# One weight region handed from stage to stage with early loads, and loads issued ahead of stores in the backward pass, in a two-layer diffusion backbone

### What is the reference?

```python
def swiglu(h, w_gate, w_up, w_down):
    return (jax.nn.silu(h @ w_gate) * (h @ w_up)) @ w_down

def ab_mixer(h, hc, w_in, w_out, ...):                       # layer 0
    p = h @ w_in                                             # 1024 x 2560
    a_out = chunk_token_mlp(p[..., :O_NA_Q], ...)
    b_out = neighbourhood_attention(q_l, k_l, v_l, k_c, v_c, rel_bias)
    y = jnp.concatenate([a_out, b_out], axis=-1) @ w_out
...
def cd_mixer(h, hc, w_in, w_out, ...):                       # layer 1
    f_l, q_l, k_l, v_l, g_l, a_l = _split_cd(h @ w_in)       # 1024 x 2080
    ...
    o_lf, _ = gla_chunked(ql, kl, vl, la_lf, s_f)
    o_lb, _ = gla_chunked(flip(ql), flip(kl), flip(vl), flip(la_lb), s_b)
    o_l = o_lf + flip(o_lb)
    y = jnp.concatenate([fourier_mix(f_l), gla_output(o_l, g_l, head_norm_w)], axis=-1) @ w_out
...
for i in range(DEPTH):
    mod = (silu_c @ ada_w[i] + ada_b[i])[:, None, :]
    sh_m, sc_m, g_m, sh_f, sc_f, g_f = jnp.split(mod, 6, axis=-1)
    h = modulate(rmsnorm(x, norm_mix_w[i]), sh_m, sc_m)
    ...
    x = x + g_m * y
    x = x + g_f * swiglu(modulate(rmsnorm(x, norm_ffn_w[i]), sh_f, sc_f), ffn_w_gate[i], ffn_w_up[i], ffn_w_down[i])
return rmsnorm(x, final_norm_w)
```

### What was edited?

One SBUF region R1 (128 x 20480 bf16, 5.2 MB) now lives through all seven stages. Each stage's weights are views of it, and the next stage's weights are loaded into it while the stage before still runs: `ab_w_in` at the start of the modulation stage, `ab_w_out` and rows 0 to 11 of the 22 row blocks of `ffn_wd` in the last tile of the mixer (and again for layer 1 in the Fourier stage), the q, k, v columns of `cd_w_in` in the last tile of layer 0's FFN, and the Fourier stage's input `FIN` at the start of the backward pass. The other ten row blocks of `ffn_wd` and the other columns of `cd_w_in` are still loaded in their own stages. In the backward pass the loads for a block are listed ahead of the store, and the store one to two steps later.

```diff
--- before.py
+++ after.py
@@ -91,6 +91,24 @@
     K.ident, K.ident_bf = mk("ident_f", [128, 128], F32), mk("ident_b", [128, 128], BF16)
     K.ones_bf, K.epsc = mk("ones_b", [128, 128], BF16), mk("epsc", [128, 1], F32)
     K.mods = [{k: mk("%s%d" % (k, l), [128, 8, 2], F32) for k in ("Am", "Bm", "Af", "Bf")} for l in range(2)]
+
+
+def wout_view(K):
+    return K.R1[:, 0:8192].rearrange("p (k n) -> p k n", k=8)
+
+
+def wd_view(K):
+    return K.R1[:, 8192:20480].rearrange("p (j n) -> p j n", j=12)
+
+
+def load_mixer_weights(K, e, l):
+
+    wv = K.inp["ab_w_out" if l == 0 else "cd_w_out"].rearrange("(kc p) n -> p kc n", p=128)
+    wdv = K.inp["ffn_wd"][l].rearrange("(j p) n -> p j n", p=128)
+    for kc in range(KC):
+        e.dma_start(out=wout_view(K)[:, kc, :], in_=wv[:, kc, :]).then_inc(*K.s_wo[l].dma())
+    for j in range(0, 12, 3):
+        e.dma_start(out=wd_view(K)[:, j:j + 3, :], in_=wdv[:, j:j + 3, :]).then_inc(*K.s_wd[l].dma())
 
 
 def phase_mod(K):
@@ -130,6 +148,8 @@
             e.dma_start(out=K.ident_bf[:, :], in_=K.inp["ident"]).then_inc(*s_idb.dma())
             e.memset(K.ones_bf[:, :], 1.0).then_inc(*s_ms.up())
             e.memset(K.epsc[:, :], EPS).then_inc(*s_ms.up())
+            for kc in range(KC):
+                e.dma_start(out=K.R1[:, kc * 2560:(kc + 1) * 2560], in_=K.inp["ab_w_in"][kc * 128:(kc + 1) * 128, :]).then_inc(*K.s_win[kc].dma())
             e.wait_ge(*s_ms.at(2))
             e.wait_ge(*s_idb.landed(1))
 
@@ -311,7 +331,7 @@
                 if it[0] == kind:
                     norm_at[it] = len([x for x in norm_at if x[0] == kind])
     with Phase(K) as p:
-        win = p.buf([128, 8, 2560], BF16)
+        win = K.R1[:, :].rearrange("p (k n) -> p k n", k=8)
         sguw, nwbc = p.buf([128, 4, 128], BF16), p.buf([128, 512], F32)
         grow, gbias, ones64 = p.buf([64, 512], F32), p.buf([64, 512], BF16), p.buf([64, 128], BF16)
         bhi, blo, ehi, elo = p.buf([128, 8, 640], BF16), p.buf([128, 8, 640], BF16), p.bufs(2, [128, 512], BF16), p.bufs(2, [128, 512], BF16)
@@ -326,7 +346,7 @@
         Ps, PTs = p.bufs(2, [128, 896], BF16), p.bufs(2, [128, 896], BF16)
         rsum, rinv = p.bufs(2, [128, 8], F32), p.buf([128, 8], F32)
         otk, oTs = p.bufs(2, [128, 512], BF16), p.bufs(2, [128, 4, 128], BF16)
-        s_w, s_sgw, s_nw, s_gb = p.ring("w", 8, True), p.sem("sgw", True), p.sem("nw"), p.ring("gb", 2)
+        s_sgw, s_nw, s_gb = p.sem("sgw", True), p.sem("nw"), p.ring("gb", 2)
         s_bi, s_be, s_x, s_cv = p.ring("bi", 2), p.ring("be", 2), p.ring("x", 4), p.sem("cv", True)
         s_bh, s_bl, s_eh, s_el = p.sem("bh"), p.sem("bl"), p.sem("eh"), p.sem("el")
         s_ini, s_hi, s_lo = p.sem("ini"), p.sem("hi"), p.sem("lo")
@@ -335,7 +355,6 @@
         s_mm, s_md, s_ma = p.sem("mm"), p.sem("md"), p.sem("ma")
         s_qk, s_max, s_exp, s_tp, s_pd, s_pv, s_ri, s_on = (p.sem(n) for n in ("qk", "max", "exp", "tp", "pd", "pv", "ri", "on"))
         s_os, s_as = p.ring("os", 2), p.sem("as")
-        wv = K.inp["ab_w_in"].rearrange("(kc p) n -> p kc n", p=128)
         ptp, ob = bank(K, 4).bitcast(BF16), bank(K, 5)
 
         def mb(m):
@@ -449,8 +468,6 @@
             e.memset(ones64[:, :], 1.0).then_inc(*s_ini.up())
             e.memset(qT[0][64:128, :, :], 0.0).then_inc(*s_ini.up())
             e.memset(qT[1][0:64, :, :], 0.0).then_inc(*s_ini.up())
-            for kc in range(KC):
-                e.dma_start(out=win[:, kc, :], in_=wv[:, kc, :]).then_inc(*s_w[kc].dma())
             e.dma_start(out=sguw[:, :, :], in_=K.inp["sguWT"]).then_inc(*s_sgw.dma())
             e.wait_ge(*s_ini.at(4))
             for h in range(8):
@@ -471,6 +488,8 @@
                 l, m, kc = n // 16, n // 8 % 2, n % 8
                 e.wait_ge(*s_qk.at(36 + 6 * n))
                 e.dma_start(out=K.WGb[l][m][kc * 128:(kc + 1) * 128, :], in_=K.inp[("ffn_wg", "ffn_wu")[m]][l][kc * 128:(kc + 1) * 128, :]).then_inc(*s_cv.dma())
+            e.wait_ge(*s_mm.at(info["U", 8, 3][1]))
+            load_mixer_weights(K, e, 0)
             edge_tables(range(16, 32))
             e.wait_ge(*s_cv.landed(32))
 
@@ -550,7 +569,7 @@
                         hT_ready(e, tau)
                         if tau == 0:
                             for kc in range(KC):
-                                e.wait_ge(*s_w[kc].landed(1))
+                                e.wait_ge(*K.s_win[kc].landed(1))
                     released(e, m - 2)
                     acc(e, mb(m)[:, :n], [win[:, kc, ci * 128:(ci + 1) * 128] for kc in range(KC)],
                         [hT[:, kc, :n] for kc in range(KC)]).then_inc(*s_mm.up())
@@ -847,14 +866,14 @@
                 sq_of["e", t, b] = len(sq_of)
     NR = 3
     with Phase(K) as p:
-        wout, wdr = p.buf([128, 8, 1024], BF16), p.buf([128, NJ, 1024], BF16)
+        wout, wda, wdb = wout_view(K), wd_view(K), p.buf([128, NJ - 12, 1024], BF16)
         xts, mx = p.bufs(2, [128, 4, 1024], F32), p.buf([128, 8, 512], BF16)
         h2s, aT = p.bufs(2, [128, 8, 512], BF16), p.buf([128, NJ, 512], BF16)
         wgs, wus, sgs = p.bufs(NR, [128, 8, 256], BF16), p.bufs(NR, [128, 8, 256], BF16), p.bufs(2, [128, 512], F32)
         gms, gfs = p.bufs(1 if last else 2, [128, 1024], F32), p.bufs(1 if last else 2, [128, 1024], F32)
         ods, hns, sqj = p.bufs(2, [128, 512], F32), p.bufs(4, [128, 1024], BF16), p.buf([128, 1024], BF16)
         sss, rss = p.bufs(2, [128, 4], F32), p.bufs(2, [128, 4], F32)
-        s_wo, s_wd, s_x, s_m = p.ring("wo", 8, True), p.ring("wd", NJ, True), p.ring("x", 8), p.sem("m")
+        s_wd, s_x, s_m = p.sem("wd", True), p.ring("x", 8), p.sem("m")
         s_wg, s_wu, s_g = p.ring("wg", NR), p.ring("wu", NR), p.ring("g", 4)
         s_om, s_or, s_xa, s_gm, s_um, s_sg, s_at = (p.sem(n) for n in ("om", "or", "xa", "gm", "um", "sg", "at"))
         s_sq, s_ln, s_rs, s_hn, s_tp, s_tv, s_ta = (p.sem(n) for n in ("sq", "ln", "rs", "hn", "tp", "tv", "ta"))
@@ -864,7 +883,6 @@
         else:
             hTo, s_ho = p.buf([128, 8, 512], BF16), p.sem("ho")
             A1, B1 = K.mods[1]["Am"], K.mods[1]["Bm"]
-        wv = K.inp["ab_w_out" if l == 0 else "cd_w_out"].rearrange("(kc p) n -> p kc n", p=128)
         wdv = K.inp["ffn_wd"][l].rearrange("(j p) n -> p j n", p=128)
         wgv = [K.WGb[l][m].rearrange("(kc p) n -> p kc n", p=128) for m in range(2)]
         tpb = K.PB[3][:, :].bitcast(BF16)
@@ -940,10 +958,14 @@
                 e.wait_ge(*s_st[s % 8].landed(s // 8 + 1))
 
         def gpsimd(e):
-            for kc in range(KC):
-                e.dma_start(out=wout[:, kc, :], in_=wv[:, kc, :]).then_inc(*s_wo[kc].dma())
-            for jj in range(NJ):
-                e.dma_start(out=wdr[:, jj, :], in_=wdv[:, jj, :]).then_inc(*s_wd[jj].dma())
+            for jj in range(0, NJ - 12, 2):
+                e.dma_start(out=wdb[:, jj:jj + 2, :], in_=wdv[:, jj + 12:jj + 14, :]).then_inc(*s_wd.dma())
+            if not last:
+                cdv = K.inp["cd_w_in"].rearrange("(kc p) n -> p kc n", p=128)
+                e.dma_start(out=K.wa[:, :, :], in_=cdv[:, :, 2048:2080]).then_inc(*K.s_wa.dma())
+                e.wait_ge(*s_om.at(OP[nt - 1, 2 * nbk[nt - 1] - 1] + 1))
+                for kc in range(KC):
+                    e.dma_start(out=wout[:, kc, :], in_=cdv[:, kc, 512:1536]).then_inc(*K.s_wq.dma())
 
         def tensor(e):
             def out_group(t, k):
@@ -952,8 +974,7 @@
                 if k == 0:
                     e.wait_ge(*s_m.landed(t + 1))
                 if t == 0 and k == 0:
-                    for kc in range(KC):
-                        e.wait_ge(*s_wo[kc].landed(1))
+                    e.wait_ge(*K.s_wo[l].landed(8))
                 if i >= 2:
                     e.wait_ge(*s_or.at(i - 1))
                 acc(e, od(i), [mx[:, kc, b * 128:(b + 1) * 128] for kc in range(KC)],
@@ -998,8 +1019,8 @@
                     if jj in F_AT and (t + 1, F_AT.index(jj)) in FP:
                         turn(FP[t + 1, F_AT.index(jj)])
                 if t == 0:
-                    for jj in range(NJ):
-                        e.wait_ge(*s_wd[jj].landed(1))
+                    e.wait_ge(*K.s_wd[l].landed(4))
+                    e.wait_ge(*s_wd.landed((NJ - 12) // 2))
                 for k in range(2 * nbk[t]):
                     b, h = divmod(k, 2)
                     i = DN[t, k]
@@ -1007,7 +1028,7 @@
                     for jj in range(NJ):
                         if k == 0 and jj in (0, NJ - 2, NJ - 1):
                             e.wait_ge(*s_at.at(NJ * t + max(jj + 1, NJ - 2)))
-                        r = e.matmul(od(i), lhsT=aT[:, jj, b * 128:(b + 1) * 128], rhs=wdr[:, jj, h * 512:(h + 1) * 512],
+                        r = e.matmul(od(i), lhsT=aT[:, jj, b * 128:(b + 1) * 128], rhs=(wda[:, jj, :] if jj < 12 else wdb[:, jj - 12, :])[:, h * 512:(h + 1) * 512],
                                      start=(jj == 0), stop=(jj == NJ - 1))
                     r.then_inc(*s_om.up())
             if not last:
```

(68 more changed lines are left out.)

### What did one profiled run look like?

How to read it: one execution, slowest core, us unless ns; L and a number is a source line. 1 busy time by engine, 2 the same in 40 slices (tenths; PEclk the granted TensorE clock), 3 DMA queues, 4 the chain that set the end, 5 groups by cost and what they waited for, 6 DMA issues and landing times. The chain is left out here.

```text
span 4100.8 us, 64794 instructions; the slowest of 8 cores (4080.6 to 4100.8 us)
## 1 busy us (share of the span) xinstructions
PE 3570.2 (87%) x21944; PEld 1819.9 (44%) x22322; DVE 1724.8 (42%) x2931; ACT 1395.3 (34%) x2551; POOL 284.5 (7%) x443
## 2 busy tenths in 40 slices
PE   8847988888738999999999859975659999999998
PEld 1224555555424444444444524444534444444443
DVE  0124666666732333333333225555633333333332
ACT  0025566665522222322222126643522222222221
POOL 0021000000030000000000012223110000000000
PEclk9969999999979999999999979987779999999999
DMA  9752233333166434544355443223384444354432
GB/s 282 234 119 78 66 66 72 67 64 47 28 143 175 141 112 125 175 133 134 96 156 152 116 101 97 95 70 107 98 205 145 140 133 118 102 165 131 136 95 80
DMA packets 554032, 492.27 MB, mean 120 GB/s; under 512 B 34666, under 2 KB 485610, under 8 KB 551532
## 3 DMA queue, kind: packets, MB, share of 16 engines
q1 hardware_dynamic: 540228, 437.21, 36.0%
q0 software_dynamic: 13488, 50.90, 7.6%
HBM read 461.24 MB, written 100.76 MB: 137 GB/s over the span
## 5 line engine op out<-in xcount | busy, mean ns | idle before, releaser
L82 PE MATMUL pb<-t 128*128 128x512 bf16 (+4 forms) x10277 | 2297.3, 379 | 221.7 <-DMA t<-cd_w_in 39.7
L82 PEld LDWEIGHTS pb<-t 128*128 128x128 bf16 (+1 forms) x10472 | 1008.7, 98 | 1404.7 <-issue 400.2
L1010 PE MATMUL pb<-t 128*128 128x512 bf16 x2849 | 626.5, 379 | 2.9
L1159 DVE TENSOR_TENSOR t<-t,pb 128x512 bf16<-128x512 f32 (+1 forms) x374 | 250.0, 672 | 793.5 <-PE pb L82 770.2
L1077 ACT ACTIVATE t<-pb 128x512 f32<-128x512 f32 (+1 forms) x374 | 217.5, 586 | 911.5 <-PE pb L82 911.0
L1100 DVE TENSOR_TENSOR t<-pb,t 128x512 f32<-128x512 f32 x264 | 182.6, 692 | 654.0 <-PE pb L1010 444.7
L1010 PEld LDWEIGHTS pb<-t 128*128 128x128 bf16 x2904 | 284.2, 98 | 342.4
L617 ACT ACTIVATE t<-pb,t 128x896 bf16<-128x896 f32 (+2 forms) x272 | 261.9, 963 | 338.2 <-DVE t L716 329.4
L1026 ACT ACTIVATE t<-t 128x1024 bf16<-128x1024 f32 x132 | 138.9, 1053 | 628.2 <-DVE t L1102 628.2
L716 DVE TENSOR_REDUCE t<-pb 128x1 f32<-128x896 f32 (+2 forms) x272 | 281.3, 1035 | 111.6 <-PE pb L503 108.0
L723 DVE COPY t<-pb 128x896 bf16<-128x896 bf16 (+2 forms) x272 | 161.2, 593 | 145.2 <-PE pb L512 103.5
(11 more groups left out here) (162 smaller groups left out, 2566.5 us busy)
## 6 DMA issues: line engine op xcount, KB each, us to landing
t<-WG SPq DMA_DIRECT2D x374, 512.0 KB, 5.1
t<-ada_w SPq DMA_DIRECT2D x24, 2048.0 KB, 11.3
t<-x SPq DMA_DIRECT2D x64, 512.0 KB, 8.2
XS<-t SPq DMA_DIRECT2D x34, 512.0 KB, 8.5
t<-MIX SPq DMA_DIRECT2D x16, 1024.0 KB, 8.3
t<-XS SPq DMA_DIRECT2D x32, 512.0 KB, 8.7
out<-t SPq DMA_DIRECT2D x32, 512.0 KB, 7.6
WG<-ffn_wg POOLq DMA_DIRECT2D x16, 704.0 KB, 7.3
```

What stands on the lines that cost most here:

```text
L82: r = pe.matmul(out, lhsT=ls[i], rhs=rs[i], start=(i == 0), stop=(i == n - 1))
L1010: r = e.matmul(od(i), lhsT=aT[:, jj, b * 128:(b + 1) * 128], rhs=wdr[:, jj, h * 512:(h + 1) * 512], start=(jj == 0), stop=(jj == NJ - 1))
L1159: e.tensor_tensor(out=aT[:, jj, :n], in0=sgs[g % 2][:, :n], in1=bank(K, 2 * (g % 2) + 1)[:, :n], op=ALU.mult).then_inc(*s_at.up())
```

### What were the times without the change?

| | before |
|---|---|
| device time, median of 3 runs | 4104.95 us (4104.93 to 4107.54) |
| profiled execution, its own time | 4102.3 us |
| span of its slowest core (core 0) | 4100.8 us |
| PE busy | 3570.2 us (87%) |
| PEld busy | 1819.9 us (44%) |
| DVE busy | 1724.8 us (42%) |
| ACT busy | 1395.3 us (34%) |
| POOL busy | 284.5 us (7%) |
| mean granted TensorE clock, core 0 | 0.942 |
| HBM read, written | 461.24 MB, 100.76 MB (137 GB/s) |

### What did the forecast say?

TensorE, busy 87% of the span, bounds the kernel and idles for DMA at stage starts and in the backward pass. Gains 44 + 27 + 7 + 24 + 18 = 120 give 3985, taken as 3990 us for unseen contention; range 3960 to 4030.

### Faster or slower?

Run time went down by 1.7%.

| | before | after |
|---|---|---|
| device time, median of all four executions | 4104.94 us | 4036.4 us |
| undisturbed runs | 4103.45 to 4107.54 us | 4033.75 to 4037.48 us |
| ratio, 95% interval | | 0.983 [0.9811, 0.985] |
| span of the slowest core | 4100.8 us | 4032.2 us (core 6) |
| PE busy | 3570.2 us (87%) | 3576.3 us (89%) |

The kernel is 68.5 us (1.7%) faster; 114.9 were forecast, and 4036.4 lies above the range of 3960 to 4030.

What follows compares the result with a forecast made beforehand.

Steps and rivals of the forecast that it cites:

- way to a slower time: Whole kernel: early loads in DMA-full stretches delay modulation and backward pass more than borders give back, WG still late; 4120 us.
- the price of the early load of ab_w_in: Modulation stage: 5.2 MB beside the modulation weights, DMA at 0.98 and 304 GB/s, make it up to 17 us later.
- The mixer's own gain: First mixer: 34 of the 38.8 us wait for weights go; net 18 after the early load's cost.
- The output stages: Both layers: with 5 of 7.6 MB of weights already there, the FFN's first product comes about 22 us earlier; together 44.
- Layer 1's start: Layer 1's projections: 27 of the 39.7 us wait come back, since they still wait for their first tile.
- The backward pass: Loads held behind a store are about half of 65.1 us, 32; FIN ahead of loads gives 8 back: 24.
- The Fourier stage: Fourier stage's start: 7 of the 17.6 us wait come back, since it still waits for a small table.

### Why the direction was right and the size wrong

**The measured outcome and its cause.** The kernel got 68.5 us faster (4104.94 to 4036.4), and the forecast was 115. The gain is the removal of waits for weights at three borders and of a wait for stores in the backward pass; by landmarks of TensorE (means over the cores), 8.3 us in layer 0's output stage, 19.5 at layer 1's start, 28.4 in the backward pass, 5.6 at the Fourier stage and 14.4 in layer 1's output stage. The first border, which had the second longest wait for weights, gave nothing: the modulation stage became 30.5 us longer and the mixer 26.7 shorter. The forecast summed 120 us by stages and the landmarks give 70.5. Short of the forecast were the first two stages (by 21.8), layer 0's output stage (13.7), layer 1's start (7.5), layer 1's output stage (7.6) and smaller pieces (about 3), while the backward pass gave 4.4 more. The prediction named the opposite outcome as its way to a slower time, early loads that delay a stage in which DMA is full by more than the border gives back. At the first border it came true; at the others and in the backward pass the net was a gain.

**The step that failed most: the price of the early load of ab_w_in.** The prediction let 5.2 MB cost up to 17 us, at the 304 GB/s of the modulation weights, against a gain of 34 in the mixer (and wrote 18 for the difference, which is 17). Measured, the load cost 30.5 us. For `ab_w_in` is float32 in DRAM and bf16 in SBUF, so that load reads 10.5 MB, and the profile's MB count what lands (640 KB for each of its eight parts of 128 x 2560). Its queue took 71.3% of the 16 engines for 45 us, 32 us' worth. The trace of the kernel before could have told: over the 43 us from 209 to 252 us, in which the mixer loaded `ab_w_in` itself, the same queue took 73.6% for 5.32 MB, also 32 us' worth (core 0; queue, kind: packets, MB, share):

```profile
q0 software_dynamic: 1249, 5.32, 73.6%
```

That the casting load is the cause is shown: 5.2 MB without a cast, at the same place and in the same queue, took 37.5% of the engines and delayed the modulation stage's first transpose by 15.4 us (from the other queue by 16.3), near the 17 forecast, against 30.2 with the cast. Whether the conversion costs or the doubled bytes read is not separated; 10.5 MB in 32 us are 327 GB/s, near the 313 GB/s of the uncast load (5.28 MB in 37.5% of 45 us), so the bytes read would suffice as the reason. The Trainium skill ("DMA: Bandwidth & Descriptors", "Rules for kernel authors") says that spreading transfers over several issuing engines doesn't help, since all run on the same 16 DMA engines and interleave. By that rule `ada_w` must be slowed by what GpSimd's queue takes, and the trace agrees: the two queues' shares add up to 94.8% of the engines, and of the first 45 us only 23.5% were left for `ada_w`.

**The place made it worse.** At the start TensorE has nothing else to do than wait for the first 2 MB of `ada_w`; its first product came at 45.2 us in place of 16.7. From there it worked with gaps of about 1 us only, as before the change, so nothing of this was made up. With the load put back to the mixer's start the kernel took 4032.78 to 4036.38 us, the same as with the early load (4033.75 to 4037.48). With the load issued after the 22nd of 24 modulation products, the modulation ended at 193.1 us, the mixer's first tiles came 17.3 us later, and 12.6 us were left over at its first output transpose: 4021.72 and 4026.43 us.

**The mixer's own gain was 28.1 us in place of 34** to its first output transpose, 26.7 over the stage. The wait of 38.3 us for weights (core 6) is gone. In its place TensorE has 3.2 us in which it waited for nothing that the profile shows, and 6.3 us for VectorE, which did four scalings of the next tile's norm (4.94 us) before it took the products' results out of PSUM:

```profile
246.12 3.57 PE L82 MATMUL pb<-t 128*128 128x256 bf16 x16 [3.22 <-issue]
255.96 3.57 PE L82 MATMUL pb<-t 128*128 128x256 bf16 x16 [6.26 <-DVE t L781]
```

38.3 less these 9.5 us is 28.8, close to the 28.1 measured; this is read from the trace and not tested by a run.

**The output stages: 14.4 us in place of 22 in layer 1, and 8.3 in layer 0.** In layer 0 the FFN's first product came about 12 us earlier (57.1 us after the mixer's last transpose in place of 69.0), and 3.6 of these were lost again by the stage's last transpose. The prediction had said that the first tile's activations, gate rows and FFN weights would still have to arrive, and took the FFN weights as the one that counts. The first residual add counted instead: VectorE waited 32.1 us for the gate rows, and TensorE stood with both of its PSUM buffers full. With the gate rows issued ahead of x, VectorE waited 29.1 us for x in layer 0 and nothing was gained there, 7.6 us in layer 1. With the 2.6 MB of `ffn_wd` that the stage still loads held back until its first output groups were done, layer 0's stage gained 9.9 us by its first FFN-input transpose and layer 1's 11.6, and the kernel took 4015.77 to 4023.14 us (ratio to before 0.9758). So the limit here is the load on the DMA engines, and in layer 0 not the order in the queue; those weights are cast on their way as well.

**Layer 1's start: 19.5 us in place of 27.** The wait for `cd_w_in` (39.7) was replaced by 11.6 us for `HT` and 11.2 us for the mask `tri`, on core 0. The prediction had the first but not the second. The mask, a small load, was last in a queue of 16 weight loads; issued first, its wait was gone and the stage's start 8.4 us shorter (21.1 in place of 29.5).

**The backward pass: near in its net, partly by luck, since both terms were too small.** The prediction took half of the 65.1 us that TensorE waited for the blocks' inputs, 32, for the loads held back behind a store, and 8 us for the Fourier input FIN ahead of the loads, net 24. Measured: with the stores put back ahead of the loads the pass took 178.1 us in place of 138.5, so the order is worth 39.6 us; and 178.1 is 11.2 above the 166.9 from before the change, which is FIN's price in that order. The net was 28.4. If FIN costs as much in the new order, its early load lost 11.2 us here for the 5.6 that it gave at the Fourier stage's start; the new order without it was not run. Spreading its four loads over the pass removed the longest wait (9.6 to 3.8 us) and left the pass at 138.6 us.

**The Fourier stage: right in size,** 5.6 us where 7 were forecast: the wait for a small table fell from 17.6 to 10.0 us on core 0 and from 17.7 to 11.9 on core 6.

**What stays open.** The 1.7 us that layer 1's projections and scan lost, the 3.6 us that layer 0's FFN gave back, and what the gains of the single experiments come to together, since no run combined them.

### What carries over to other kernels?

Before a load is moved early, price it by the engine time of its own kind of transfer (its share of the 16 engines times the window, taken from where it runs now: here 32 us), not by the GB/s of its neighbours (17 us): a casting load cost here about what twice its landed bytes would. Then look at what the new place has under way: at the start of the stage, where TensorE had nothing else to do, the load cost 30.5 us, none of it made up, and late in the same stage 17.3. A wait that is removed uncovers the next one; list everything that the first tile needs with its landing time, down to a mask at the end of a queue, and keep out of that stretch what is needed only later.

### What did the runs show of the hardware that was not expected?

- A DMA that casts float32 to bf16 took about twice the engine time for the same bytes landed: 5.28 MB in 1296 packets, 71.3% of 16 engines over 45 us against 37.5% without the cast.
- DMA can be full at a low rate: share 1.00 at 188 GB/s (counted as the bytes that land) with the casting load beside `ada_w`, against 0.98 at 304 GB/s with `ada_w` alone.
- Uncast, GpSimd's and SyncE's queues delayed the stage's first transpose alike, by 15.4 and 16.3 us.
